# Constant products in TensorE's waits, another order of loads, and longer modulation runs in a three-layer mixture-of-experts kernel

**Profiler page.** One profiled execution on the slowest core, in us unless ns is written; L12 is line 12 of the kernel. 1 busy time (PEld: TensorE's weight loads), 2 busy tenths in 40 slices (PEclk: granted clock), 3 DMA queues, 4 the chain that ended last, 5 costly groups with the idle time before them and its releaser, 6 DMA issues.

```text
span 1625.6 us, 31652 instructions
## 1 busy us (share of the span) xinstructions
PE 1325.0 (82%) x12376; PEld 694.1 (43%) x12377; DVE 441.5 (27%) x1329; ACT 394.2 (24%) x766; POOL 44.7 (3%) x68
## 2 busy tenths in 40 slices
PE   4999976878666776799969979987889897999875
PEld 3655443444332332355546544433337544444331
DVE  1004366432111121122234532211122533212112
ACT  2101234112111121122223312222232322222212
POOL 2100210000000000000000000000000000000000
PEclk9999988979998898899979988999899997999998
DMA  9969200769999999989764086999992145679994
GB/s 353 363 219 294 91 5 14 285 267 410 410 410 410 410 410 410 410 355 410 304 247 156 1 337 264 418 417 417 419 369 85 71 165 227 245 293 418 418 417 183
DMA packets 126304, 479.77 MB, mean 295 GB/s; under 512 B 9185, under 2 KB 19774, under 8 KB 109550
## 3 DMA queue, kind: packets, MB, share of 16 engines
q1 hardware_dynamic: 122496, 468.61, 73.6%
q0 software_dynamic: 2848, 8.86, 1.8%
q10 hardware_dynamic: 910, 1.59, 0.3%
HBM read 477.05 MB, written 1.97 MB: 295 GB/s over the span
## 4 chain that ended last, share of the span: by engine, by line
PE 58%; SPq 18%; DMA 10%; DVE 6%; issue 4%; ACT 2%; ACTq 0%; POOL 0%; DVEq 0%; PEldq 0%
SPq L511 18%; PE psum L1105 7%; DMA store<-in_w_up 7%; PE psum L1807 6%; PE psum L757 5%; PE psum L1083 5%; PE psum L1056 5%; PE psum L1096 4%; PE psum L1116 3%; PE psum L1803 2%; PE psum L1123 2%; PE psum L1345 2%; PE psum L1357 2%; PE psum L1390 1%; PE psum L634 1%
## 5 line engine op out<-in xcount | busy, mean ns | idle before, releaser
L1096 PE MATMUL psum<-store 128*32 128x256 f32 x2624 | 177.8, 412 | 64.8 <-DMA store<-in_w_expert_up 64.7
L1105 PE MATMUL psum<-store 128*32 128x256 f32 x2432 | 151.4, 405 | 30.9 <-DMA store<-in_w_up 30.4
L1247 DVE TENSOR_TENSOR store<-store,psum 128x128 f32<-128x128 f32 x79 | 22.7, 288 | 537.8 <-ACT store L1180 537.8
L1096 PEld LDWEIGHTS psum<-store 128*32 128x32 f32 x2624 | 79.5, 116 | 147.5 <-DMA store<-in_w_expert_up 95.2
L1056 PE MATMUL psum<-xn,store 128*32 128x256 f32 (+1 forms) x992 | 133.8, 501 | 3.7 <-DVE store L1210 3.7
L1083 PE MATMUL psum<-store 32*128 32x256 f32 (+1 forms) x992 | 128.1, 472 | 1.9 <-ACT store L1185 1.9
L1105 PEld LDWEIGHTS psum<-store 128*32 128x32 f32 x2432 | 85.6, 116 | 86.7 <-issue 37.8
L1180 ACT ACT_TABLE_LOAD x79 | 101.4, 1283 | 48.8 <-issue 48.5
L1180 ACT ACTIVATE store<-psum 128x128 f32<-128x128 f32 x79 | 21.9, 278 | 319.1 <-PE psum L1096 186.7
L1807 PE MATMUL psum<-store 128*128 128x512 f32 x224 | 97.7, 593 | 0.0
L1083 PEld LDWEIGHTS psum<-store 32*128 32x128 f32 (+1 forms) x992 | 58.2, 187 | 75.5 <-issue 70.2
(11 more groups left out here) (325 smaller groups left out, 1419.1 us busy)
## 6 DMA issues: line engine op xcount, KB each, us to landing
store<-in_w_expert_up SPq DMA_DIRECT2D x128, 1024.0 KB, 18.3
store<-in_w_expert_down SPq DMA_DIRECT2D x64, 1024.0 KB, 18.3
store<-in_w_gate SPq DMA_DIRECT2D x64, 1024.0 KB, 20.5
store<-in_w_up SPq DMA_DIRECT2D x64, 1024.0 KB, 22.1
store<-in_w_down SPq DMA_DIRECT2D x64, 1024.0 KB, 20.8
store<-in_w_mod SPq DMA_DIRECT2D x12, 2048.0 KB, 15.2
store<-in_w_in SPq DMA_DIRECT2D x6, 2048.0 KB, 12.9
store<-in_w_out SPq DMA_DIRECT2D x6, 2048.0 KB, 15.1
```

The lines of the kernel that those rows point to most:

```text
L1096: mm = pe.matmul(out_(j), chosen_rows(k, 0), wt[:, kk, :, j, :], start=(k == 0), stop=(k == KD - 1))
L1105: mm = pe.matmul(out_(j), chosen_rows(k, e), wt, start=(k == 0), stop=(k == KD - 1))
```

**Old kernel.**

| | before |
|---|---|
| median of 3 runs | 1628.95 us (1625.55 to 1629.85) |
| the profiled execution's own time | 1627.51 us |
| its span in the trace | 1625.6 us |
| mean granted TensorE clock | 0.928 of full speed |
| TensorE matmul busy | 1325.0 us, 82% |
| VectorE, ScalarE busy | 441.5 us, 394.2 us |
| HBM read | 477.05 MB, 295 GB/s over the span |

**Task.**

```python
mod = c_act @ w_mod + b_mod                       # first layer only: 1024 x 6144
h   = rms_norm(x, g1) * (1 + mod[1]) + mod[0]     # second kind: rms_norm(x, g1)
y   = concat(mixers(h @ w_in)) @ w_out
x   = x + mod[2] * y                              # second kind: x + y
h2  = rms_norm(x, g2) * (1 + mod[4]) + mod[3]     # second kind: rms_norm(x, g2)
# router: best of 4 groups, then best 2 of its 8 experts
x   = x + mod[5] * moe(h2)                        # 32 experts; second kind: x + moe(h2)
```

**Patch.** Four kinds of edit. `idle_pe` multiplies the identity with 512 constant columns into an unused bank; `idle_sum_pe` adds a product of zeros with constants to bank 0. TensorE executes them, in its program order, behind the output projection, behind the clearing, between and behind the transposes of each norm, in the routing waits, and in the wait for the norm that opens each layer of the second kind. Three expert loads wait for `gla_y` or `q_sb` in place of `mixed`, and two loads of round 2 go behind those that wait for `resid`. A modulation load brings half the rows of 1024 columns instead of all rows of 512, so that its contiguous runs are 4 KB instead of 2 KB.

```diff
             if kind == "mod":
-                src = ins["w_mod"][0].rearrange("(k p) n -> p k n", p=P)[:, :, 512 * j:512 * j + 512]
-                sp.dma_start(w_cols(slot, 512), src).then_inc(sem, 16)
+                half, pair = j % 2, j // 2
+                src = ins["w_mod"][0].rearrange("(k p) n -> p k n", p=P)[:, 4 * half:4 * half + 4, D * pair:D * pair + D]
+                sp.dma_start(piece_at(slot, 4 * D).rearrange("p (k n) -> p k n", k=4), src).then_inc(sem, 16)
...
-        def expert_loads(sp, plan, sources, dense_done, adds):
+        def expert_loads(sp, plan, sources, turned, dense_done, adds):
...
             for j in range(ROUND):
                 first_use(0, j, 1)
-            sp.wait_ge(sems["mixed"], dense_done)
+            sp.wait_ge(*turned)
             for j in (2, 4, 5):
                 first_use(None, j, 0)
+            sp.wait_ge(sems["mixed"], dense_done)
             for j in range(3):
                 first_use(2, j, 3)
-            for j in range(ROUND):
+            for j in range(4):
                 first_use(1, j, 2)
             sp.wait_ge(sems["resid"], adds)
             for j in (0, 1, 3):
                 first_use(None, j, 0)
+            for j in range(4, ROUND):
+                first_use(1, j, 2)
...
             for b in range(4):
                 pe.matmul(ps[b], zeros, X[:, 0, 0:512], start=True, stop=True)
-
-        def norm_pe(pe, at):
+            idle_sum_pe(pe, 4)
+
+        def idle_pe(pe, n, bank=6):
+
+            for _ in range(n):
+                pe.matmul(ps[bank], ident, const0[:, 0:512], start=True, stop=True)
+
+        def idle_sum_pe(pe, n):
+
+            for _ in range(n):
+                pe.matmul(ps[0], zeros, const0[:, 0:512], start=False, stop=True, skip_group_check=True)
+
+        def norm_pe(pe, at, idle):
             for t in range(NT):
                 pe.wait_ge(*at("xn"))
+                if t:
+                    idle(1)
                 for b in range(4):
                     for k in (2 * b, 2 * b + 1):
                         o = S * (k % 2) + P * t
                         mm = pe.transpose(ps[4 + b][:, o:o + P], xn[:, t, P * k:P * k + P], ident)
                     if t == NT - 1:
                         mm.then_inc(sems["x_T"], 1)
+            idle(2)
             pe.wait_ge(*at("xT_v", 2))
             pe.wait_ge(*at("xT_s", 2))
...
             mm.then_inc(sems["logits"], 1)
+            idle_sum_pe(pe, 3)
+            for n in (6, 1):
+                pe.wait_ge(*at("lg"))
+                idle_sum_pe(pe, n)
             pe.wait_ge(*at("route"))
...
             mm.then_inc(sems["rank_mm"], 1)
+            idle_sum_pe(pe, 2)
...
-                expert_loads(sp, plan, second_sources(layer), 2 + layer, NT * (4 + 2 * layer))
+                expert_loads(sp, plan, second_sources(layer), (sems["q_sb"], NT * (1 + layer)), 2 + layer, NT * (4 + 2 * layer))
...
             for layer in range(2):
 
-                norm_pe(pe, at)
+                idle_pe(pe, 4)
+                for _ in range(NT * (2 - layer)):
+                    pe.wait_ge(*at("resid"))
+                    idle_pe(pe, 4)
+                norm_pe(pe, at, lambda n: idle_pe(pe, n, bank=0))
...
                 out_rest_pe(pe, at, piece_ready, "wout2")
-                clear_pe(pe, at, 3 * NT if layer == 0 else 2 * NT)
-                norm_pe(pe, at)
+                idle_pe(pe, 4)
+                clear_pe(pe, at, NT)
+                norm_pe(pe, at, lambda n: idle_sum_pe(pe, n))
                 experts_pe(pe, at, plan, 2, 1 + layer)
...
-            expert_loads(sp, plan, first_sources(), 1, NT)
+            expert_loads(sp, plan, first_sources(), (sems["gla_y"], 1), 1, NT)
...
             def modulate_mm(j):
+                half = j % 2
                 slot = piece_ready(("mod", j))
-                w = w_cols(slot, 512)
-                for k in range(KD):
-                    for g in range(4):
-                        mm = pe.matmul(ps[j % 2][32 * g:32 * g + 32, 0:P], cT[:, k, :], w[:, k, P * g:P * g + P],
-                                       start=(k == 0), stop=(k == KD - 1))
-                mm.then_inc(sems["mod_mm"], 1)
+                w = piece_at(slot, 4 * D).rearrange("p (k n) -> p k n", k=4)
+                for n in range(2):
+                    for k in range(4):
+                        for g in range(4):
+                            mm = pe.matmul(ps[n][32 * g:32 * g + 32, 0:P], cT[:, 4 * half + k, :],
+                                           w[:, k, 512 * n + P * g:512 * n + P * g + P],
+                                           start=(half == 0 and k == 0), stop=(half == 1 and k == 3))
+                    if half == 1:
+                        mm.then_inc(sems["mod_mm"], 1)
...
             out_rest_pe(pe, at, piece_ready, "wout")
+            idle_pe(pe, 4)
             clear_pe(pe, at, NT)
-            norm_pe(pe, at)
+            norm_pe(pe, at, lambda n: idle_sum_pe(pe, n))
             experts_pe(pe, at, plan, 1, 0)
```

**Estimate beforehand.** The prediction took the dependent path of residual, norm, routing and first expert round to set the end. Losses of 7.3 us in routed stages and opening norms, less 3 us gained by modulation loads, gave net 4 us: 1633 us, range 1619 to 1642.

**Effect.** Run time went up by 0.92%.

The changed kernel took **1643.59 us** (median of 4 runs, 1639.66 to 1644.37) beside 1628.16 us before (1625.55 to 1629.85): ratio 1.0092, 95% interval 1.0069 to 1.0116. It is about 15 us slower. The profiled execution is the fastest of the four, 1639.66 us with a span of 1637.8 us, 12.2 us above the span before.

A forecast was written before the change was run, and what follows sets the result against it.

The forecast's parts named there:

- The routed path between the residual and the first expert round: Residual, norm, routing, first expert round: one dependent path sets the end; shortening it by x brings the stage forward about x.
- moving loads earlier only fills slots that then wait: Expert loads around the routed path: loading earlier alone was claimed to fill slots that already wait; no separate size given.
- The ten products in the routing wait: Between logits and the wait for the route: ten products take 8.7 us where TensorE idled 5.03 us, 3.7 us over.
- The products round the residual and the norm: Behind the residual: products end about 4 us later than the old transposes, plus 0.9 us for one between two tiles.
- the full clock gives back: Routed path: estimated gains of 1.6 us in router, 1.4 us in first up products, 3.5 us in gather, rank products and turns.
- The three routed stretches lose 1.0, 2.8 and 1.5 us: Layer by layer: 1 us lost in the first, with longer residual wait and colder up products; 2.8 and 1.5 us later.
- The two opening norms lose 2 us together: Norms opening a layer: up to 17 us of products where 13.64 us was idle; projection regains about 2 us; 1 us lost each.
- The modulation loads with runs of 4 KB gain 3 us: At the start: doubled runs should lift the loads from 375 GB/s towards the expert loads' 410 GB/s, gaining 3 us.
- The strongest way to the faster side: Full clock shortens small products and first rounds more than taken; loads start the stream 3 us sooner in five places: 1615 us.

**Why the kernel became slower, and where the prediction failed.**

**The main cause is the length of the constant products.** TensorE took them in program order, and one of 512 float32 columns takes 0.87 us (ten in 8.66 us). They fill each wait and go on after what the wait was for has arrived: where TensorE had idled 5.03 us for the second layer's routing, the ten held it for 8.66 us. With the products halved in width, and nothing else changed, the kernel took 1614.5 us, 29 us less than the change and 0.9917 of before; with the products alone and the old loads it took 1644.1 us; without any products 1622.5 us. So the same idea at half the length turns a loss of 15 us into a gain of 15 us.

The Trainium skill, FP8 and Floating Point Precision, TensorE Precision Notes, states that a true float32 product makes four passes through the array. By that, if a pass takes one column a cycle, an estimate for 512 columns at 2.4 GHz is 4 x 512 / 2.4 = 853 ns; the trace agrees, 0.87 us.

Three kinds of stretch are compared below, each in one traced execution of a kernel. A *routed stretch* runs from the end of a layer's output projection to the end of the first expert round's up products, an *opening norm* from the last expert round to the end of the next layer's first projection, the *mixers* from there to the end of the output projection. At half width the three routed stretches together are 20.0 us shorter than with the change, and the two opening norms 8.1 us.

Point by point:

- *The routed path between the residual and the first expert round sets the end; a delay there moves the stage as a whole.* Right. The three routed stretches grew by 3.3, 3.3 and 1.7 us, while the expert stretches behind them hardly changed (475.3 to 474.5, 222.2 to 222.8, 236.7 to 238.3 us). That moving loads earlier only fills slots that then wait fits too, though it is not settled: SyncE's longest wait for a freed slot in the first layer was 26.7 us before, 28.9 us with the new load order and no products, 30.0 us with the products and the old order, and 34.0 us with both.
- *The ten products in the routing wait overrun it by 3.7 us.* Right in the second layer, and the largest term by itself: 8.66 us against 5.03 us. With five at that place the kernel took 1633.6 us, 10 us less than the change.
- *The products round the residual and the norm delay the router by about 4.9 us; the full clock gives back 1.6 us in the router, 1.4 us in the up products and 3.5 us in the small products.* Near: in the second layer the router started 14.85 instead of 9.47 us after the output projection, 5.4 us later, and the full clock gave back 1.4, 1.4 and, from the first rank product to the first up product, 2.8 us.
- *The three routed stretches lose 1.0, 2.8 and 1.5 us.* The last two hold within 0.5 us, but the terms as listed leave 2.1 us for a layer, and the prediction does not show how it came to three different ones. The first measured 3.3 us. What failed there is the price of the ten products, taken at full clock, 8.7 us: the granted clock fell to half behind the router (0.84 over the ten), and they took 10.4 us.
- *The two opening norms lose 2 us together.* Right: 1.1 and 1.5 us.
- *The modulation loads with runs of 4 KB gain 3 us.* Wrong. They were to approach 410 GB/s; in the window from 14 to 34 us the queues moved 388 to 394 GB/s in the four traced kernels with the new runs, and 375 and 379 GB/s in the two with the old ones. The last load that TensorE awaits there did come 0.3 to 1.6 us sooner, at 31.8 to 32.7 instead of 33.0 and 33.4 us. But in three of the four kernels the granted clock was at half behind that wait, and the 64 records took 3.3 to 3.6 us instead of 1.95 us. The first projection then starts at 42.2 to 44.3 us with the new runs and at 43.0 and 43.3 us with the old ones: no gain shows. The fourth group of modulation products before, after the change, and without products:

```profile
33.41 1.95 PE L1731 MATMUL psum<-store 128*32 128x128 f32 x64 [3.52 <-DMA store<-in_w_mod]
```

```profile
32.25 1.95 PE L1761 MATMUL psum<-store 128*32 128x128 f32 x64 [2.31 <-DMA store<-in_w_mod]
```

```profile
31.83 3.27 PE L1761 MATMUL psum<-store 128*32 128x128 f32 x64 [3.19 <-DMA store<-in_w_mod]
```

- *Nothing was forecast for the mixers behind the opening norms.* They took 98.8 and 97.0 us before; in the three traces with full-width products they took 99.7 and 99.9, 99.9 and 99.7, and, in the change itself, 95.3 and 100.0 us. Five of these six are 1 to 3 us longer. The granted clock goes with it: with the products alone it averages 0.75 over the second layer's query and key products and 0.90 over the attention behind them, before it was 0.84 and then 1.00. The two rows of each kernel below, first before and then with the products alone, show it.

```profile
895.00:906.00 11.00, 10.53 (x24) 5.07 (x24) 3.84 (x12) 1.27 (x3) 0.00 (x0) 0.84 0.00 0
906.00:922.00 16.00, 13.82 (x78) 9.71 (x80) 10.84 (x32) 9.24 (x30) 0.00 (x0) 1.00 0.00 1
```

```profile
899.00:911.00 12.00, 11.54 (x24) 5.86 (x24) 3.78 (x12) 1.09 (x2) 0.00 (x0) 0.75 0.00 0
911.00:928.00 17.00, 14.60 (x71) 10.03 (x71) 10.67 (x32) 8.96 (x27) 0.00 (x0) 0.90 0.00 1
```

In the sixth, the change's second layer with 95.3 us, the granted clock stayed at 1.00 from 841 to 963 us. The same eight records of query and key products, behind the same wait of 2.20 us, took 4.51 us in the second layer before, and 2.82 us in the second and 5.46 us in the third layer of the change:

```profile
895.25 4.51 PE L1436 MATMUL psum<-store 128*128 128x512 f32 x8 [2.20 <-DVE store L1582]
```

```profile
899.24 2.82 PE L1463 MATMUL psum<-store 128*128 128x512 f32 x8 [2.20 <-DVE store L1610]
1283.73 5.46 PE L1463 MATMUL psum<-store 128*128 128x512 f32 x8 [2.20 <-DVE store L1610]
```

The sum in the trace with products alone, whose span is 16.8 us longer than that of before: 8.4 us in the routed stretches, 2.6 us in the opening norms and 3.9 us in the two later mixers make 14.9 us; gains and losses in the other stretches leave 2 us more, of which 1.6 us lie in the first layer's mixers and stand in the trace without products too. The forecast had 5.3, 2, and none, less 3 us for the loads: 4 us. So the mechanism, products that overrun their waits, was right, and three terms were mis-sized: the gain of 3 us at the start did not come; the routed stretches lost 8.4 instead of 5.3 us, most of the difference in the first layer; and the mixers, put at nothing without a reason, lost about 4 us in that trace. In the profiled execution of the change, the fastest of its four, the two later mixers together lost nothing (95.3 and 100.0 against 98.8 and 97.0 us); the other three, 3 to 5 us longer, were not traced.

The strongest way to the faster side, full clock outweighing the overrun and the loads starting sooner, was put at 1615 us. The kernel at half width took 1614.5 us, but that is another kernel: there the clock outweighed shorter products, and no run shows the part of the loads.

Two things stay open. What makes the clock fall once, twice or not at all in the mixers was not tried by itself; the change's second layer shows that full-width products ahead do not always bring it about. And whether the new load order and modulation runs are worth anything is not settled: beside no products they came with 6.6 us (interval 1.3 to 9.8 us), much of it in stretches that merely met a higher clock, and beside full-width products with 0.5 us.

**What to carry to other kernels.**

Filler work that keeps an engine's clock up must end before what the engine waits for, since the engine takes it in program order and does not drop it. Read the length of one filler from its row, at the lower clock too (ten took 8.7 us at full clock and 10.4 us where part of them ran at half), multiply, and compare it with the idle time in the bracket of the waiting row. If the brackets vanish after the change, the filler may have become the bottleneck; in the fastest kernel here, at half width, brackets of 0.2 to 0.6 us were back in the third layer. A load that starts earlier has gained nothing yet if a later wait of the loading queue grows instead.

**What the runs showed of the hardware that was not expected.**

A busy TensorE does not always hold the full clock. With TensorE busy without a gap, the ten products behind the first layer's router averaged 0.84 of full clock and took 10.4 us, while in the second layer, behind the same instructions, they ran at 1.00 and took 8.7 us (windows of the change, first and second layer):

```profile
330.40:341.00 10.60, 10.60 (x25) 4.71 (x24) 5.91 (x37) 0.41 (x2) 0.00 (x0) 0.84 0.00 0
974.20:983.00 8.80, 8.80 (x24) 4.02 (x23) 5.91 (x37) 0.41 (x2) 0.00 (x0) 1.00 0.15 60
```

In windows of 1 us the first layer's clock reads 1.00 up to 330 us, 0.84, then 0.50 from 331 to 334 us, 0.96, and 1.00 again. Just before it fell, TensorE had spent 3.6 us on the router, 32 records of 36 columns each. In the four traces with products it fell in 5 of the 12 routed stretches, each time in the course of the router or within 0.3 us behind it, and stood at half for 3 to 7 us; before the change it fell there in all three layers, and in the second it stood at half from 967 to 987 us. Why the router is followed by a fall in some layers and not in others was not tried.

Equal instructions also met different clocks from trace to trace: the third layer's router took 6.65 us before and 3.73 us in the kernel without products, and the mixers of the first layer took 268.1 us in one trace and 269.6 to 269.8 us in five. These are traces of different kernels; for one kernel the mean granted clock of each execution is known, and it lay between 0.918 and 0.935 over the 24 runs of before, the highest in the fastest of them (1616.95 us).

The Trainium skill, TensorE: Matmul & The Clock Gate, What's actually happening, says that the number of products that run at the lower level varies between runs of one kernel. The 24 mean clocks fit that, but no two traces of one kernel are there to count the products.

Differences of 1 to 4 us in one stretch of one trace are thus weak evidence by themselves. The losses of the routed stretches stand better: they are 38.7, 37.7 and 37.6 us both with the change and with the products alone. The verdicts above rest on medians of 4 to 10 runs.
